# Low parts of layer 0's output weights kept in DRAM, and four key pages loaded one stage earlier

## What was changed

A third low buffer (`LOW` = 3) is added to the ring. Of layer 0's output weights, the low parts of even chunks are stored to DRAM in the first token group, those of odd chunks in the second. Even chunks of the second group, and all chunks of the third, take their low part from there by a load, and GpSimd only casts. `page_was(t)` tells which page's transposition frees the buffer of page t: key pages 3 to 6 are loaded at the last projection job into the space of the value pages. The sum that makes the mask of the new rows moves from VectorE to GpSimd.

```diff
+LOW = 3
...
-def split_range(pool, w, jobs, lo, hi):
+def split_range(pool, w, jobs, lo, hi, fewer=0):
...
-        pool.wait_ge(w["hi_ready"], j + 1)
+        pool.wait_ge(w["hi_ready"], j + 1 - fewer)
...
-            "lo": arena.take(f"w_lo_{tag}", [P, SPL, KD, P], F32R),
+            "lo": arena.take(f"w_lo_{tag}", [P, LOW, KD, P], F32R),
...
+        def kept(j):
+            g, k = divmod(j - N_IN, nk)
+            return 0 <= j - N_IN < N0 - N_IN and (g == 0 and k % 2 == 0 or g == 1 and k % 2 == 1)
+
+        def loaded(j):
+            g, k = divmod(j - N_IN, nk)
+            return 0 <= j - N_IN < N0 - N_IN and (g == 1 and k % 2 == 0 or g == 2)
...
+        def low_kept(eng, j):
+
+            n = kept_up_to(j) - 1
+            eng.wait_ge(s_lowst[n % 4], 16 * (n // 4 + 1))
+
+        def keep_low(sp, j):
+
+            sp.wait_ge(w["split"], j + 1)
+            sp.dma_start(low_d[(j - N_IN) % nk], w["lo"][:, j % LOW].rearrange("p a n -> p (a n)").bitcast(F32)).then_inc(s_lowst[(kept_up_to(j) - 1) % 4], 16)
+
+        def load_low(sp, j):
+
+            k = (j - N_IN) % nk
+            sp.wait_ge(w["used"], j - LOW + 1)
+            for x in range(N_IN, j):
+                if kept(x) and ((x - N_IN) % nk == k or x == j - LOW):
+                    low_kept(sp, x)
+            sp.dma_start(w["lo"][:, j % LOW].rearrange("p a n -> p (a n)").bitcast(F32), low_d[k]).then_inc(s_lowld[j % LOW], 16)
...
                         stream_weight(sp, w, j, jobs[j])
+                        if kept(j - RAW):
+                            keep_low(sp, j - RAW)
+                        if loaded(j - 1):
+                            load_low(sp, j - 1)
...
+                    elif j == 32:
+                        sp.wait_ge(s_FG, 2)
+                        sp.wait_ge(s_lout, 48)
+                        for t in range(VR):
+                            sp.dma_start(K_ahead[:, t], cache_k[page(KR + t)].rearrange("a k h d -> (a k) (h d)")).then_inc(s_first, 16)
...
-                split_range(pool, w, jobs, N_IN, N0 + 2)
+                for j in range(N_IN, N0):
+                    pool.wait_ge(w["landed"][j % RAW], 16 * (j // RAW + 1))
+                    pool.wait_ge(w["used"], j - SPL + 1)
+                    raw, hi, lo = (w[n][:, j % r].rearrange("p a n -> p (a n)") for n, r in (("raw", RAW), ("hi", SPL), ("lo", LOW)))
+                    pool.tensor_copy(hi, raw).then_inc(w["split"] if loaded(j) else w["hi_ready"], 1)
+                    if not loaded(j):
+                        pool.wait_ge(w["hi_ready"], j + 1 - sum(loaded(x) for x in range(N_IN, j)))
+                        if kept(j - LOW):
+                            low_kept(pool, j - LOW)
+                        pool.tensor_tensor(lo, raw, hi.bitcast(F32), ALU.subtract).then_inc(w["split"], 1)
...
                         pe.wait_ge(w["split"], j + 1)
+                        if loaded(j):
+                            pe.wait_ge(s_lowld[j % LOW], 16 * loads_up_to(j))
...
+        AHEAD = KR + VR
+
+        def page_was(t):
+
+            return t % KR if t < AHEAD + KR else t - KR
...
-                        if t >= KR:
-                            sp.wait_ge(s_Kt, t - KR + 1)
+                        sp.wait_ge(s_Kt, page_was(t) + 1)
...
                         if t >= VR:
                             sp.wait_ge(s_pv, t - VR + 1)
+                        else:
+                            sp.wait_ge(s_Kt, KR + t + 1)
...
+                w = P // NT
+                while w > 1:
+                    w //= 2
+                    plink(pool, pool.tensor_tensor(mpre[:, 0:w, :], mpre[:, 0:w, :], mpre[:, w:2 * w, :], ALU.add))
+                pool.tensor_scalar(nmask[:, :], mpre[:, 0, :], 1.0, -NEG, ALU.subtract, ALU.mult).then_inc(s_c, 1)
...
-                    link(dve, dve.tensor_reduce(nmask[:, :], mpre[:, :, :].rearrange("p h c -> p c h"), AX_X, ALU.add))
-                    link(dve, dve.tensor_scalar(nmask[:, :], nmask[:, :], 1.0, -NEG, ALU.subtract, ALU.mult))
```

More of the change, by code:

```diff
@@ L75, in stream_weight @@
         w["landed"][j % RAW], 16)
-def split_range(pool, w, jobs, lo, hi):
+def split_range(pool, w, jobs, lo, hi, fewer=0):
     for j in range(lo, hi):
         kt = jobs[j].shape[1]
-        raw, high, low = (w[n][:, j % r, 0:kt, :] for n, r in (("raw", RAW), ("hi", SPL), ("lo", SPL)))
+        raw, high, low = (w[n][:, j % r, 0:kt, :] for n, r in (("raw", RAW), ("hi", SPL), ("lo", LOW)))
         pool.wait_ge(w["landed"][j % RAW], 16 * (j // RAW + 1))
@@ L97, in product @@
             pe.wait_ge(moving_ready, k0 + k + 1)
-        for s, (wt, act) in enumerate(((hi, act_hi), (hi, act_lo), (lo, act_hi))):
+        for s, (wt, act, slot) in enumerate(((hi, act_hi, j % SPL), (hi, act_lo, j % SPL), (lo, act_hi, j % LOW))):
             for c in range(NCH):
-                mm = pe.matmul(acc[:, c, 0:CH], wt[:, j % SPL, k, :], act[:, k0 + k, c * CH:(c + 1) * CH],
+                mm = pe.matmul(acc[:, c, 0:CH], wt[:, slot, k, :], act[:, k0 + k, c * CH:(c + 1) * CH],
                                start=first and k == 0 and s == 0, stop=last and k == kt - 1 and s == 2)
@@ L161, in build @@
     g_d = scratch("g_d", (KA, P, T))
+    low_d = scratch("low_d", (KA, P, D))
     x1_d = scratch("x1_d", (TT, P, D))
@@ L221, in build @@
     early_at = early.at
+    K_ahead = Arena(V_at).take("K_ahead", [P, VR, D])
     ps = ctx.enter_context(nc.psum_tensor("ps", [P, 8, BANK], F32))
@@ L644, in stage_front @@
         s_in = [sem(f"s_in_{tag}{i}") for i in range(4)]
+        s_lowst, s_lowld = [sem(f"s_lowst{i}") for i in range(4)], [sem(f"s_lowld{i}") for i in range(LOW)]
         s_lead = [sem(f"s_lead_{tag}{i}") for i in range(4)]
@@ L655, in stage_front, with kept_up_to, loads_up_to @@
         N0 = len(jobs)
+        def kept(j):
[4 more added lines that the diff above has]
+            return 0 <= j - N_IN < N0 - N_IN and (g == 1 and k % 2 == 0 or g == 2)
+        def kept_up_to(j):
+            return sum(kept(x) for x in range(N_IN, j + 1))
+        def loads_up_to(j):
+            return sum(loaded(x) for x in range(N_IN, j + 1) if x % LOW == j % LOW)
+        def low_kept(eng, j):
[11 more added lines that the diff above has]
+            sp.dma_start(w["lo"][:, j % LOW].rearrange("p a n -> p (a n)").bitcast(F32), low_d[k]).then_inc(s_lowld[j % LOW], 16)
         a = Arena(rows_at)
@@ L827, in _ @@
                                 sp.dma_start(x_in[0:rows_of(t), i, :], x_p[:, t, :] if t < QB else x_s).then_inc(s_x[i], 16)
+                load_low(sp, N0 - 1)
                 sp.dma_start(pt[:, :], page_table.rearrange("(a b) g -> a (b g)", a=1)).then_inc(s_pt, 16)
@@ L874, in first_loads @@
                                 s_first, 16)
-                FIRST = KR + 2 + 3 + 2 + 4
+                    elif j == 32:
[3 more added lines that the diff above has]
+                            sp.dma_start(K_ahead[:, t], cache_k[page(KR + t)].rearrange("a k h d -> (a k) (h d)")).then_inc(s_first, 16)
+                FIRST = KR + 2 + 3 + 2 + 4 + VR
                 for j in range(len(kinds)):
@@ L905, in _ @@
                 split_range(pool, w, jobs_in, 2, len(jobs_in))
-                split_range(pool, w, jobs, N_IN, N0 + 2)
+                for j in range(N_IN, N0):
[8 more added lines that the diff above has]
+                        pool.tensor_tensor(lo, raw, hi.bitcast(F32), ALU.subtract).then_inc(w["split"], 1)
+                split_range(pool, w, jobs, N0, N0 + 2, sum(loaded(x) for x in range(N_IN, N0)))
                 normed.pool(pool, normed.last_parts(0, KD))
-                split_range(pool, w, jobs, N0 + 2, N0 + LAST_KV + 4)
+                split_range(pool, w, jobs, N0 + 2, N0 + LAST_KV + 4, sum(loaded(x) for x in range(N_IN, N0)))
                 pool.memset(one[:, :], 1.0).then_inc(s_cst, 1)
@@ L918, in _ @@
                                    pattern=[[NT, NB], [0, NH]], channel_multiplier=-1).then_inc(s_cst, 1)
-                split_range(pool, w, jobs, N0 + LAST_KV + 4, len(jobs))
+                split_range(pool, w, jobs, N0 + LAST_KV + 4, len(jobs), sum(loaded(x) for x in range(N_IN, N0)))
             @block.tensor
@@ L1034, in _ @@
                         pe.wait_ge(w["split"], j + 1)
+                        if loaded(j):
+                            pe.wait_ge(s_lowld[j % LOW], 16 * loads_up_to(j))
                         if g == 0:
                             pe.wait_ge(s_low, k + 1)
-                        hi, lo = (w[n][:, j % SPL].rearrange("p a n -> p (a n)") for n in ("hi", "lo"))
+                        hi, lo = (w[n][:, j % r].rearrange("p a n -> p (a n)") for n, r in (("hi", SPL), ("lo", LOW)))
                         for i, t in enumerate(tiles):
@@ L1073, in first_chunks @@
                     pe.wait_ge(w["split"], N0 + n + 1)
-                    hi, lo = (w[name][:, (N0 + n) % SPL] for name in ("hi", "lo"))
+                    hi, lo = (w[name][:, (N0 + n) % r] for name, r in (("hi", SPL), ("lo", LOW)))
```

(25 more changed lines are left out.)

## What the kernel has to compute

```python
# layer 0: pooling mixer
u, z = jnp.split(h @ in_w, 2, axis=-1)
...
y = (mixed * jax.nn.silu(z)) @ out_w            # out_w: (2048, 1024)
x = x + gate * rmsnorm(y, post_g[0])
# layer 1: shared k, v, forget gates, then q and z
kvf = rmsnorm(x, kv_g) @ kv_w
qz = h @ b_in_w[0]
# sample tokens attend to 16 pages of 128 cached rows each, 8 sequences: 128 pages
s = jnp.einsum('bqhd,bkhd->bhqk', q, k) * HEAD_DIM ** -0.5 + (fq - fk)
o = jnp.einsum('bhqk,bkhd->bqhd', softmax(where(mask, s, NEG)), v)
```

## The kernel as it stood

| what | value |
| --- | --- |
| time, median of 3 runs | 1892.16 us (1890.44 to 1899.46) |
| the profiled execution | 1896.77 us, span 1895.1 us |
| TensorE busy | 1787.2 us (94%), mean granted clock 0.986 |
| VectorE, ScalarE, GpSimd busy | 835.7, 505.9, 620.6 us |
| layer 0's output product | first matmul at 547.1 us, last at 777.5 us |
| TensorE there idle until GpSimd's low part | 40.4 us in 30 times, of weight loads (23.8) and matmuls (16.7) |
| GpSimd there idle before its casts | 25.4 us until TensorE, 11.5 us until a weight load |
| DMA share in 560:580, 640:660, 720:740 us | 0.65, 0.40, 0.46 (236, 133, 144 GB/s) |
| a 512 KB load of these weights, issue to landing | 3.6 us (median) |
| projections | to 1212 us; first transposes of attention at 1218.5 us |
| TensorE busy in 1200:1300, 1300:1400 us | 78%, 99.6% |

### One profiled run, no edit

The page is one execution under the profiler, slowest core; times in us unless marked ns, Lnnn a source line. Parts: engine busy times, 40 slices in busy tenths (PEclk is TensorE's granted clock), DMA queues, the critical chain, the costliest instruction groups (busy, mean ns, idle before and its releaser), DMA issues. The chain is left out here.

```text
span 1895.1 us, 31586 instructions
## 1 busy us (share of the span) xinstructions
PE 1787.2 (94%) x12416; PEld 1460.2 (77%) x12416; DVE 835.7 (44%) x1212; ACT 505.9 (27%) x985; POOL 620.6 (33%) x520
## 2 busy tenths in 40 slices
PE   4999999999999999889999999869999999999898
PEld 2999999999987776689999999746656565665586
DVE  2720604416344758551110010166667666666453
ACT  3210100101121222220000010135554555555421
POOL 2422223232358878422222233301111111112540
PEclk8999999999999999999999999899999999999999
DMA  9223233242266444234433343278888988987742
GB/s 345 83 88 107 94 104 117 81 135 65 70 215 229 150 139 144 90 105 123 118 73 103 94 168 130 88 244 302 316 300 304 326 318 300 317 308 265 249 132 76
DMA packets 202158, 332.48 MB, mean 175 GB/s; under 512 B 34977, under 2 KB 135994, under 8 KB 199651
## 3 DMA queue, kind: packets, MB, share of 16 engines
q1 hardware_dynamic: 172147, 288.24, 45.8%
q10 hardware_dynamic: 29864, 42.22, 6.3%
HBM read 285.95 MB, written 44.45 MB: 174 GB/s over the span
## 5 line engine op out<-in xcount | busy, mean ns | idle before, releaser
L100 PE MATMUL ps<-actH,w_hi_a 128*128 128x352 f32 x1656 | 362.4, 327 | 0.0
L86 POOL CAST w_hi_a<-w_raw_a 128x1024 fp32r<-128x1024 f32 (+1 forms) x129 | 135.9, 1054 | 675.9 <-PE ps L100 554.4
L100 PE MATMUL ps<-actH,w_lo_a 128*128 128x352 f32 x1656 | 357.0, 323 | 0.0
L100 PE MATMUL ps<-actL,w_hi_a 128*128 128x352 f32 x1656 | 356.4, 323 | 0.0
L88 POOL TENSOR_TENSOR w_lo_a<-w_raw_a,w_hi_a 128x1024 fp32r<-128x1024 f32 (+1 forms) x129 | 316.1, 2451 | 10.3
L100 PEld LDWEIGHTS ps<-actH,w_hi_a 128*128 128x128 f32 x1656 | 280.1, 189 | 13.6 <-issue 13.4
L100 PEld LDWEIGHTS ps<-actH,w_lo_a 128*128 128x128 f32 x1656 | 284.3, 188 | 0.0
L100 PEld LDWEIGHTS ps<-actL,w_hi_a 128*128 128x128 f32 x1656 | 281.2, 188 | 0.0
L2257 DVE COPY KT<-ps 128x512 f32<-128x512 f32 x128 | 88.1, 690 | 212.2 <-PE ps L1944 211.3
L1944 PE MATMUL ps<-ident,K 128*128 128x128 f32 x1024 | 140.6, 282 | 23.2 <-DMA K<-in_cache_k_dram 8.8
L1838 POOL TENSOR_SCALAR diag<-ident,rinv 128x128 f32<-128x128 f32 x128 | 76.0, 606 | 263.7 <-DVE rinv L2205 263.7
(11 more groups left out here) (246 smaller groups left out, 2288.8 us busy)
## 6 DMA issues: line engine op xcount, KB each, us to landing
K<-in_cache_k_dram SPq DMA_DIRECT2D x128, 512.0 KB, 5.8
V<-in_cache_v_dram SPq DMA_DIRECT2D x128, 512.0 KB, 5.3
w_raw_a<-in_a_out_w_dram SPq DMA_DIRECT2D x48, 512.0 KB, 3.6
ada<-in_ada_w_dram SPq DMA_DIRECT2D x16, 1024.0 KB, 7.3
w_raw_a<-in_a_in_w_dram SPq DMA_DIRECT2D x32, 512.0 KB, 5.9
g_d<-g ACTq DMA_DIRECT2D x16, 528.0 KB, 2.7
mov_t<-g_d SPq DMA_DIRECT2D x16, 528.0 KB, 4.6
ada<-in_ada_w_dram SPq DMA_DIRECT2D x16, 512.0 KB, 4.6
```

Of the source, the lines that this page charges most:

```text
L86: pool.tensor_copy(high, raw).then_inc(w["hi_ready"], 1)
L100: mm = pe.matmul(acc[:, c, 0:CH], wt[:, j % SPL, k, :], act[:, k0 + k, c * CH:(c + 1) * CH], start=first and k == 0 and s == 0, stop=last ...
```

## Forecast, written ahead of the run

The prediction took TensorE and GpSimd together to bound layer 0's output product. Last group 7 us gained, middle 0, first +2, attention 5 us gained: -10 us, so 1882 us, range 1871 to 1894 us.

## Timing with the edit

The edit hardly moved the run time (+0.44%).

The kernel became slower: 1905.64 us (1901.72 to 1908.52) against 1894.34 us before in the same session, a ratio of 1.0044 with a 95% interval of 1.0026 to 1.0062: some 8 us, between 5 and 12 by the interval (the two medians are 11.3 us apart). The profiled execution after took 1906.59 us, its span is 1904.9 us, 9.8 us longer than before.

What follows compares the result with a forecast made beforehand.

Steps and rivals of the forecast that it cites:

- The middle group was put at 0 us: Output product, middle token group: 8 subtractions dropped, but low-part loads queue behind weight loads, so TensorE waits as before: 0 us.
- The way to a slower kernel that the prediction named: Low-part loads queued behind stores and weight loads stall TensorE 2 to 3 us per middle-group pair: about 1896 us; slower, 0.06.
- The last group was to give 7 us: Output product, last token group: all 16 subtractions dropped, GpSimd only casts, loads have two jobs of lead: about 7 us gained.
- The first group was put at +2 us: Output product, first token group: work kept, eight more stores on DMA engines that are 65% busy: +2 us.
- Attention was put at -5 us: Attention's start: four more key pages ahead and the mask on GpSimd take 5 us off.
- The three waits that the prediction named: Attention's start: TensorE waits 1.2 and 2.0 us for key pages and 2.3 us before the second score product.
- The prediction's bound of 31 us less 7: Layer 0's output product, 48 weight jobs: at most 31 us to be had, less some 7 us of transposes.

## Afterwards

### Why the prediction was wrong

The forecast was 1882 us, 10 us faster; the kernel became 8 us slower (ratio 1.0044).

The main cause: in the middle token group TensorE waits for loads of low parts, because SyncE issues such a load only after it has waited for GpSimd's split of the job before, and behind a weight load and a store in the same queue. The middle group took 93.8 us instead of 78.7. With the low parts' loads issued ahead of that wait and of those two transfers, and nothing else changed, the group took 80.4 us and the kernel 0.35% less than before the change, instead of 0.44% more. As the attention's part alone made it 0.39% less, the low parts then neither cost nor gave anything that is clear of noise. From the forecast's -10 us to the +9.8 us of the profile, the middle group makes up 15 us and the last group, where 7 us were to be gained, 7.5; the attention took 2.5 us back.

Point by point:

- *The middle group was put at 0 us.* This step failed; it measured +15.0 us. The prediction estimated 6.5 us from a split to the landing (8.2 us in the pair told next) and took the waits to be as long as before. It left out that the split itself ends 4.4 us after TensorE starts the first of its two remaining jobs: in one pair the split began at 635.42 us and the job that needed the low part could start at 648.01, 12.6 us later, against 8.3 us of work. A third of that chain, 4.4 us, is the split of an odd job, which the change leaves on GpSimd in this group, and which the low part's load does not need. The way to a slower kernel that the prediction named, stalls of 2 to 3 us in each pair behind stores and weight loads, was the right mechanism (3.7, 1.5 and 1.7 us were seen, in every second pair), but given too little weight, and its 1896 us were too low: it had no wait behind the residual, and no stretch at 1.2 GHz after a wait.
- *The residual's loads were not seen at all.* SyncE's program holds a block of loads of 1 to 1.5 MB (the residual, x) between the 15th and the 16th job of the later groups. Low parts issued behind it made TensorE wait 8.0 us in the middle group, and 4.7 us in the last. The kernel before had the same block, and waited only 3.8 us for it, since only a weight load lay behind it. Moving the low part's load ahead of the block as well gave only 1.4 us more, which is not clear of noise, as that weight load, and the split behind it, then became the wait again (4.8 us).
- *The last group was to give 7 us.* It gave none as built (77.9 against 77.4 us). The mechanism was there: with the low parts issued early and ahead of the residual it took 69.9 us, 7.5 less than before. But the projections behind it then took 440.3 us instead of 434.7, beginning with a wait of 3.2 us at their first job. So the 7 us were to be had in this group and hardly in the kernel: with the low parts' loads mended in both ways it took 0.46% less than before the change, and with the attention's part alone 0.39% less, a difference within the intervals.
- *The first group was put at +2 us*, for eight more stores; it measured +2.2. That the stores cost it was not run apart.
- *Attention was put at -5 us.* With this part alone in, the kernel took 7.4 us less than before (ratio 0.9961). The mechanism was right and the term too small. The three waits that the prediction named make 5.5 us; before the change three more for key pages follow, of 2.0, 1.3 and 1.8 us, before the prompt's scores begin, and after it the waits for pages there are 1.2 and 2.1 us.

(The 40.4 us of waits for low parts in the table before count the same waits twice, 23.8 us at weight loads and 16.7 at the matmuls behind them. The prediction's bound of 31 us less 7 does not rest on them.)

A rival was that 21 MB of added traffic slow every load. Weight loads of the middle group did take longer, 4.6 us instead of 3.6, but with the same traffic in another order, where they took 5.0 us, the loss of the middle group was gone but for 1.7 us. The traffic alone is not the cause; whether a place in the queue would cost as much with less of it was not tried.

The Trainium skill, "DMA: Bandwidth & Descriptors", section "Queues, rings and completion order", says that on each DMA engine the descriptors of a queue are consumed in ring order; the traces agree, with 4.0 us to landing for a low part first in line, 5.4 behind one transfer and 6.0 behind two (medians of six loads). The Trainium skill, "DMA: Bandwidth & Descriptors", section "Anatomy of one DMA — SWDGE (gpsimd) path", says that a semaphore wait happens on the issuing sequencer and not in the DMA engine; here SyncE held the low part's load back for a split that this load did not need. With only that wait put back, the middle group of the profile took 84.5 us instead of 80.4; the kernel's 0.16% lie within the intervals.

### What to carry to other kernels

A load that replaces computed data must be timed from the moment at which its issuer gets to it, not from the moment at which it could start: read the issuing engine's program in order, add what it waits for and what lies ahead in its queue, and hold the sum against the work that the consumer has left. Issue the loads with the earliest conditions first, ahead of waits that they don't need and of stores that nobody waits for soon. Look for rare blocks in that program (here the residual's loads), as they hit every load behind them, and moving one load ahead can leave the next in its place. And ask what the next stage gives back: here even the best order of the loads was not clearly faster than leaving the low parts as they were.

### What the runs showed of the hardware that was not expected

With fewer subtractions on GpSimd, an instruction of VectorE in the same stage took less than half its time. The gated product of the post-normalisation, by line (shortest, median, longest ns, first and last start), before and after:

```profile
L1455 DVE SCALAR_TENSOR_TENSOR y_t<-y_t,rstd_t,G_t x9: 1267/3061/3410, 627.8 to 787.8; 128x1024 f32<-128x1024 f32 x8, 32x1024 f32<-32x1024 f32 x1
```
```profile
L1516 DVE SCALAR_TENSOR_TENSOR y_t<-y_t,rstd_t,G_t x9: 1267/1277/1285, 628.6 to 804.1; 128x1024 f32<-128x1024 f32 x8, 32x1024 f32<-32x1024 f32 x1
```

All nine took 1.27 to 1.28 us after the change; before, six of them took 2.75 to 3.41 us. The timelines show which instruction of GpSimd stretched them. One of the six, before the change, and the one of nine that was long with the low parts' loads issued early:

```profile
631.49 3.24 POOL L88 TENSOR_TENSOR w_lo_a<-w_raw_a,w_hi_a 128x1024 fp32r<-128x1024 f32 x1
632.41 3.40 DVE L1455 SCALAR_TENSOR_TENSOR y_t<-y_t,rstd_t,G_t 128x1024 f32<-128x1024 f32 x1
```
```profile
635.31 3.22 POOL L965 TENSOR_TENSOR w_lo_a<-w_raw_a,w_hi_a 128x1024 fp32r<-128x1024 f32 x1
636.23 3.39 DVE L1516 SCALAR_TENSOR_TENSOR y_t<-y_t,rstd_t,G_t 128x1024 f32<-128x1024 f32 x1
```

All of the long ones began while a subtraction of GpSimd ran, and ended 1.1 us after it; after the change none of the nine met a subtraction. Where a cast began soon after one of them (at 631.23 us after the change, 0.2 us later), the product kept its 1.28 us, and the cast took 2.0 instead of 1.04 us. What this gave in time was not measured; before the change, TensorE's matmuls waited only 1.1 us in the whole product for VectorE's tiles.
